# Fewer and reordered semaphore waits in the gated-delta recurrence of a hybrid decoder layer

**Trace summary.** The page is one execution under the profiler, slowest core; times in us unless marked ns, Lnnn a source line. Parts: engine busy times, 40 slices in busy tenths (PEclk is TensorE's granted clock), DMA queues, the critical chain, the costliest instruction groups (busy, mean ns, idle before and its releaser), DMA issues.

```text
span 2857.9 us, 57832 instructions; the slowest of 8 cores (2831.1 to 2857.9 us)
## 1 busy us (share of the span) xinstructions
PE 2609.4 (91%) x18963; PEld 1739.1 (61%) x18963; DVE 1485.4 (52%) x3262; ACT 917.9 (32%) x2487; POOL 331.1 (12%) x278
## 2 busy tenths in 40 slices
PE   5788989999989999989679799999999999999997
PEld 4577767778767777767567544544544454445543
DVE  5666776776766667668455323344234422443245
ACT  5735454565545464455321101200000000000004
POOL 3100000001100001111122100101110111101102
PEclk9999989999989999999868789999999999999999
DMA  9544243244342435554547884656744675467643
GB/s 226 130 77 73 51 74 65 61 68 77 68 67 58 66 56 62 57 68 58 132 136 206 208 153 96 94 64 76 89 52 52 74 89 65 40 74 89 74 43 135
DMA packets 517420, 250.47 MB, mean 88 GB/s; under 512 B 364649, under 2 KB 488453, under 8 KB 513418
## 3 DMA queue, kind: packets, MB, share of 16 engines
q0 software_dynamic: 307152, 105.00, 33.8%
q1 hardware_dynamic: 209838, 140.73, 19.2%
q10 hardware_dynamic: 144, 1.05, 0.1%
HBM read 302.02 MB, written 49.71 MB: 123 GB/s over the span
## 4 chain that ended last, share of the span: by engine, by line
PE 81%; DVE 7%; issue 4%; DMA 4%; ACT 3%; SPq 1%; DVEq 0%; POOL 0%; ACTq 0%; POOLq 0%
PE pb L1351 12%; PE pb L1791 12%; PE pb L1787 12%; PE pb L1800 12%; PE pb L1766 4%; PE pb L1385 4%; PE pb L1303 4%; PE pb L1293 3%; PE pb L1287 2%; DVE tmb L2342 2%; PE pb L1623 1%; PE pb L1517 1%; PE pb L1510 1%; DMA xs<-xin 1%; PE pb L1655 1%
## 5 line engine op out<-in xcount | busy, mean ns | idle before, releaser
L1351 PE MATMUL pb<-hT,w 128*128 128x348 bf16 (+1 forms) x2976 | 521.5, 321 | 34.0 <-DVE K L2345 14.2
L1351 PEld LDWEIGHTS pb<-hT,w 128*128 128x128 bf16 x2976 | 292.0, 101 | 176.5 <-issue 41.2
L2342 DVE TENSOR_TENSOR fft<-sil,pb 128x512 bf16<-128x512 f32 x132 | 73.2, 555 | 605.5 <-PE pb L1791 605.5
L1787 PE MATMUL pb<-h2t,wg 128*128 128x512 bf16 (+1 forms) x2112 | 364.7, 326 | 0.0
L1791 PE MATMUL pb<-h2t,wu 128*128 128x512 bf16 (+1 forms) x2112 | 364.7, 326 | 0.0
L2316 ACT ACTIVATE sil<-pb 128x512 f32<-128x512 f32 x132 | 64.8, 491 | 928.9 <-PE pb L1787 928.9
L1800 PE MATMUL pb<-wd,fft 128*128 128x512 bf16 x1584 | 344.0, 379 | 0.7 <-DVE x L2342 0.7
L2342 DVE TENSOR_TENSOR x<-x,pb 128x512 f32<-128x512 f32 x396 | 269.8, 687 | 70.4 <-PE pb L1800 70.1
L1787 PEld LDWEIGHTS pb<-h2t,wg 128*128 128x128 bf16 x2112 | 179.4, 98 | 168.3
L1791 PEld LDWEIGHTS pb<-h2t,wu 128*128 128x128 bf16 x2112 | 178.9, 98 | 166.1
L1800 PEld LDWEIGHTS pb<-wd,fft 128*128 128x128 bf16 x1584 | 154.5, 98 | 185.3 <-issue 1.6
(11 more groups left out here) (391 smaller groups left out, 3852.5 us busy)
## 6 DMA issues: line engine op xcount, KB each, us to landing
w<-w_in POOLq DMA_DIRECT2D x52, 512.0 KB, 7.3
wg<-w_gate POOLq DMA_DIRECT2D x44, 512.0 KB, 7.3
wu<-w_up POOLq DMA_DIRECT2D x44, 512.0 KB, 9.6
wd<-w_down POOLq DMA_DIRECT2D x11, 2048.0 KB, 21.5
xs<-xin SPq DMA_DIRECT2D x17, 1024.0 KB, 7.9
xs<-xin SPq DMA_DIRECT2D x36, 256.0 KB, 2.9
y<-yb SPq DMA_DIRECT2D x9, 1024.0 KB, 3.9
gbc<-GRd SPq DMA_DIRECT2D x32, 256.0 KB, 4.0
```

The source lines that it names most:

```text
L1351: ins = pe.matmul(b[:, 0:n + 4], W3[:, kc, :], hT3[:, kc, t0:t0 + n + 4], start=(kc == 0), stop=(kc == 15))
L1787: ins = pe.matmul(b[:, 0:n], wg[:, kc, :], H2T3[:, kc, t0:t0 + n], start=(kc == 0), stop=(kc == 15))
L2342: done(dve.tensor_tensor(out, a, b, op), *what)
```

**Timings so far.**

| what | value |
|---|---|
| median of 3 runs | 2863.46 us |
| profiled execution, its own time | 2859.67 us |
| its span (slowest core, core 1) | 2857.9 us |
| spans of the 8 cores | 2831.1 to 2857.9 us |
| granted TensorE clock, by core | 0.943 to 0.952 |
| busy: TensorE, VectorE, ScalarE | 91%, 52%, 32% of the span |
| chain that ended last: TensorE, VectorE, "issue", ScalarE | 81%, 7%, 4%, 3% of the span |
| busy TensorE, VectorE, ScalarE, from 130 to 400 us | 237.94, 183.66, 135.42 us |
| the same, from 700 to 1040 us | 308.12, 225.08, 182.71 us |

**Task.**

```python
def step(S, inp):
    u_i, w_i, qk_i, qd_i, kd_i, gl_i = inp
    v_new = u_i - jnp.einsum('bhcd,bhde->bhce', w_i, S)
    o = jnp.einsum('bhcd,bhde->bhce', qd_i, S) + jnp.einsum('bhij,bhje->bhie', qk_i, v_new)
    S = S * gl_i[..., None, None] + jnp.einsum('bhcd,bhce->bhde', kd_i, v_new)
    return S, o

S, o = lax.scan(step, S0, (u, w, qk, q_dec, k_dec, g_last))
```

**Modification.** No instruction that computes is added, removed or moved. A wait for an event that is the same for several steps is made only at the first of them (`cv`, `kd` every 8 steps; `lv`, `kt`, `vt` every 4). Waits for a buffer's last reader (`ps` of `o` or `upd` in ScalarE's `x`, `ps` of `x` in VectorE's `ks`) and for the state before (`S` in VectorE's `up`) are dropped. TensorE's `up` waits for one of ScalarE's two results, the later one, in place of both. Where other waits are left, the one for the newest result comes last.

```diff
         def ks(u, t):
-            pe.wait_ge(*C.at('cv', u, 0, t // 8))
+            if t % 8 == 0:
+                pe.wait_ge(*C.at('cv', u, 0, t // 8))
             if t > 0:
                 pe.wait_ge(*C.at('S', u, t - 1))
...
         def x(u, t):
+            if t % 4 == 0:
+                pe.wait_ge(*C.at('lv', u, t // 4, 64, 'P'))
             pe.wait_ge(*C.at('ks', u, t))
-            pe.wait_ge(*C.at('lv', u, t // 4, 64, 'P'))
             put(pe.matmul(SC[:, 128:256], tl(PBM, t), RHS[t % 2], start=True, stop=True), 'x', u, t)
 
         def up(u, t):
-            pe.wait_ge(*C.at('xk', u, t))
-            pe.wait_ge(*C.at('kt', u, t // 4))
-            if t >= 8:
-                pe.wait_ge(*C.at('x', u, t))
+            if t % 4 == 0:
+                pe.wait_ge(*C.at('kt', u, t // 4))
+            pe.wait_ge(*C.at('x' if t >= 8 else 'xk', u, t))
             put(pe.matmul(SC[:, 256:384], tl(KTM, t), XK[t % 2], start=True, stop=True), 'upd', u, t)
...
         def x(u, t):
+            if t % 8 == 0:
+                act.wait_ge(*C.at('kd', u, t // 8))
             act.wait_ge(*C.at('ps', 'x', u, t))
-            act.wait_ge(*C.at('kd', u, t // 8))
-            if t >= 2:
-                act.wait_ge(*C.at('ps', 'o' if t >= 10 else 'upd', u, t - 2))
             ps = SC[:, 128:256]
...
         def ks(u, t):
             h = UNITS[u][1]
+            if t % 4 == 0:
+                dve.wait_ge(*C.at('vt', u, t // 4))
             dve.wait_ge(*C.at('ps', 'ks', u, t))
-            dve.wait_ge(*C.at('vt', u, t // 4))
-            if t >= 2:
-                dve.wait_ge(*C.at('ps', 'x', u, t - 2))
-            elif u > 0:
-                dve.wait_ge(*C.at('ps', 'x', u - 1, 15))
             stt(RHS[t % 2], SC[:, 0:128], NEG3[:, t, h:h + 1], tok(u, 1, t), ALU.mult, ALU.add, 'ks', u, t)
 
         def up(u, t):
             h = UNITS[u][1]
-            dve.wait_ge(*C.at('ps', 'upd', u, t))
-            if t > 0:
-                dve.wait_ge(*C.at('S', u, t - 1))
             if t > 8:
                 dve.wait_ge(*C.at('ps', 'o', u, t - 1))
...
             if u == 0 and t % 8 == 0:
                 dve.wait_ge(*C.at('tot', t // 8))
+            dve.wait_ge(*C.at('ps', 'upd', u, t))
             new = SB[(t + 1) % 2]
```

**Effect.** Run time went down by 0.57%.

The changed kernel took 2841.14, 2846.41 and 2848.82 us, beside 2858.72 to 2864.76 us of the kernel before. The ratio is 0.9943, 95% interval 0.9924 to 0.9963: about 16 us less (11 to 22). Three of the six executions of the changed kernel, in which the cores of one or both dies were granted a lower clock, are left out, as is one of the kernel before. Forecast were 2855 us and 8.5 us less: the direction and the range held, the size was half.

What follows compares the result with a forecast made beforehand. TensorE was taken to bound the recurrence, busy 273.55 of 300 us. Stops won 7 us and VectorE's chain 4 us; 11 us less a quarter gave 2863.5 - 8.5 = 2855 us, range 2844 to 2864 us.

Steps and rivals of the forecast that it cites:

- Where the change acts: Recurrence only: TensorE's idle 9%, some 75 of 850 us, or stretches through VectorE or ScalarE; no change after 1040 us.
- The price of a wait on ScalarE: Ahead of ScalarE's instruction: two of three waits, 0.05 to 0.06 us apart, go, winning about 0.11 us a step.
- on VectorE: A step wins about as much as ScalarE's 0.11 us at VectorE's right-hand side, and 0.05 us at its state update.
- The price of a wait on TensorE: At TensorE in each recurrence step: perhaps 0.05 us won where it was already standing.
- 45 x 0.15 = 7 us: At each of TensorE's 45 standstills for the recurrence the late result comes about 0.15 us earlier: 7 us.
- The count of 45 stops: TensorE stood still for the recurrence only 17 + 16 + 12 = 45 times, 52.5 us in all.
- A quarter taken off for stalls met again: A quarter off the 11 us, since a shortened stall is partly met again at the next with another cause.
- VectorE as the chain: Where VectorE is itself the chain: about 350 fewer waits at 0.055 us, 19 us, perhaps a fifth on the chain, 4 us.
- The prediction's own reason for a smaller gain: Waits were passed while the engine was still busy with its instruction before; under 0.2% gained; chance of within 0.2%: 0.32.
- The clock: Recurrence: a denser TensorE granted 0.92, not 0.94, costs 16 us, giving 2871 us; given little, slower by over 0.2%: 0.06.

**Why the time fell by 16 us, and the prediction saw half of it.**

**The main cause.** A wait that is long satisfied still takes 106 ns on TensorE, 69 ns on VectorE and 55 ns on ScalarE, and where it stands behind the wait for the newest result, the result lies there meanwhile. With all waits kept and only their order changed, the recurrence, from the first to the last update matmul, fell from 852.1 us (mean of two traces, 853.2 and 850.9) to 842.9 us; with the whole change it is 838.9 us. Of the 842.9 us, 105.4 were at TensorE's lower clock of 1.2 GHz, hardly less than the 106.2 of the 850.9 us, so the order's gain is not one of the clock. Of the 13.2 us, then, 9.2 are the order, and 4 came with the waits that are no longer made. Of those 4 us, the runs put all on VectorE and ScalarE: with the order right and waits taken away there alone it was 837.8 us, on TensorE alone 842.5 us, a distance of 4.7 us where two traces of one kernel differ by 2.3 and 0.5 us. Three more satisfied waits behind the newest result on TensorE, on top of the whole change, made it 855.9 us, longer than before the change.

**Where the change acts: right.** The prediction said that only TensorE's idle time in the recurrence, or stretches that go through VectorE or ScalarE, could be won, and nothing after 1040 us. In the first trace of either kernel the recurrence took 14.6 us less, and the rest of the span was 1994.4 us before and 1996.7 us after.

**The price of a wait on ScalarE: right; on VectorE: somewhat low.** It was read from three pieces about 0.05 us apart ahead of one ScalarE instruction, two of which went: 0.11 us. The delay from the matmul to ScalarE fell from 207 to 97 ns. VectorE was given the same 0.055 us a wait, and its waits are 69 ns apart.

**The price of a wait on TensorE: the term that was mis-sized.** It was put at "perhaps 0.05". It is 0.106 us: the delay from VectorE's right-hand side (`rhs`) to the solve's matmul (`x`) fell from 221 to 116 ns, that from ScalarE's `xk` to the update's matmul from 219 to 114 ns. Such a wait stood behind the result at every `x`, and at the update in steps 0 to 7 of 16; in steps 8 to 15 the update's newest result was waited for last before the change too. So a stop was worth more than the 0.15 us in the product "45 x 0.15 = 7 us". With the prices of the traces, a stop ahead of `x` is shorter by 2 x 0.069 + 0.106 = 0.24 us, one ahead of the update behind `xk` by 2 x 0.055 + 0.106 = 0.22 us, and one ahead of the next step's first matmul (`ks`), where one or two waits on VectorE no longer stand behind the result, by about 0.10 us; over 17, 12 and 16 stops this is 8.3 us. The 8 stops behind ScalarE's second result, which the count left out, are all in steps 12 to 14 and give 0.11 us each, so the estimate is 9.2 us. The order alone measured 9.2; that they meet to a tenth is luck, as the traces of one kernel differ by 2 us.

**The count of 45 stops: near.** It was read from the steps where TensorE was seen idle. Three more waits of 106 ns ahead of each matmul lengthened the recurrence by 17.1 us, as much as 54 hand-overs out of 384 on the path would.

**A quarter taken off for stalls met again: not borne out.** The estimate of 9.2 us takes nothing off and meets the measured 9.2. TensorE's part of the change alone gave 5.2 us and VectorE's and ScalarE's part alone 7.8 us, together 13.0 us of the 13.2 of the whole change, so neither part used up what the other won.

**VectorE as the chain, put at 4 us: the size came near, the mechanism is not shown.** The prediction had 350 fewer waits at 0.055 us and a fifth of them on the chain. The 4 us beyond the order do come with the waits taken from VectorE and ScalarE. But with the order alone, all waits kept, VectorE was seen to work off its waits while it executed the instruction before: ahead of one right-hand side six waits were passed, from 636.57 to 636.97 us, while the instruction before it ran until 637.10 us, and the right-hand side started at 637.02 us, back to back with it. Added up from the starts of waits and instructions, ScalarE and VectorE stood idle behind satisfied waits ahead of `xk`, `rhs` and the state update for some 25 us a core before, some 2 us with the order alone and some 1 us with the whole change; ahead of VectorE's other instructions another 1 us went. So no more than about 2 of the 4 us can be waits paid by VectorE itself. The prediction's own reason for a smaller gain, that waits are passed while the engine is still busy, is right for these waits; it was wrong for those behind the newest result.

**The clock: named only as a risk, and it went the other way.** A denser TensorE was feared to be granted 0.92 in place of 0.94. The traces of the whole change show less time at the low clock. Busy time in three windows from 420 to 500 us, before the change (on core 1, and after it on core 7: window, length, busy us by engine in the order PE, weight load, DVE, ACT, POOL, then the granted clock):

```profile
420.00:430.00 10.00, 6.15 (x21) 4.48 (x22) 7.12 (x16) 2.35 (x11) 0.00 (x0) 0.55 0.48 115
430.00:470.00 40.00, 40.00 (x402) 33.20 (x400) 22.64 (x57) 18.71 (x51) 3.67 (x3) 0.98 0.27 50
...
480.00:500.00 20.00, 16.81 (x110) 13.07 (x111) 12.89 (x34) 7.60 (x22) 1.63 (x2) 0.74 0.76 112
```

and after it:

```profile
420.00:430.00 10.00, 6.72 (x23) 4.79 (x24) 7.01 (x16) 2.35 (x11) 0.00 (x0) 0.52 0.54 128
430.00:470.00 40.00, 40.00 (x403) 33.43 (x402) 22.79 (x57) 18.92 (x51) 3.68 (x3) 0.99 0.27 47
...
480.00:500.00 20.00, 17.54 (x144) 14.69 (x143) 13.95 (x38) 9.24 (x31) 2.28 (x2) 0.83 0.79 114
```

The granted clock is 0.98 and 0.99 where TensorE is busy for all of 40 us, and 0.55 and 0.52 where it mostly stood for the recurrence. From 480 to 500 us it is 0.74 before and 0.83 after. In the timeline (start us, us, engine, line, tiles; in brackets the idle time before and what ended it) such a place looks like this before:

```profile
421.35 0.76 PE L1510 MATMUL pb<-rhs,pbm 128*128 128x128 f32 x2 [3.67 <-DVE rhs L2345]
422.94 0.77 PE L1517 MATMUL pb<-xk,ktm 128*128 128x128 f32 x2 [0.83 <-ACT xk L2060]
...
425.99 0.77 PE L1510 MATMUL pb<-rhs,pbm 128*128 128x128 f32 x2 [0.85 <-DVE rhs L2345]
427.58 0.77 PE L1517 MATMUL pb<-xk,ktm 128*128 128x128 f32 x2 [0.83 <-ACT xk L2060]
```

and after:

```profile
420.82 0.77 PE L1512 MATMUL pb<-rhs,pbm 128*128 128x128 f32 x2 [3.90 <-DVE rhs L2345]
422.48 0.77 PE L1518 MATMUL pb<-xk,ktm 128*128 128x128 f32 x2 [0.89 <-ACT xk L2060]
...
425.27 0.77 PE L1512 MATMUL pb<-rhs,pbm 128*128 128x128 f32 x2 [0.66 <-DVE rhs L2345]
426.65 0.76 PE L1518 MATMUL pb<-xk,ktm 128*128 128x128 f32 x2 [0.61 <-ACT xk L2060]
```

The last two stops are 0.2 us shorter each; the first two, 3.67 and 0.83 us before, are not. The Trainium skill, page "TensorE: Matmul & The Clock Gate", section "What's actually happening", says that the throttled clock is the default and that activity lifts it; these windows agree, with 0.98 where TensorE was busy throughout and 0.55 where it was busy for 6.15 of 10 us.

Per core, the time at 1.2 GHz from the first to the last update matmul was 111.4 and 106.2 us before, 98.1 and 97.3 us with the change, 105.4 us with the order alone, 102.4 us with waits gone from TensorE besides, and 96.0 us with them gone from VectorE and ScalarE instead. Between the 2200th and the 2400th matmul of that part, for one, it is 10.7 us in both traces of before, 9.4 us with the order alone, and 7.3 and 7.7 us with the change. Some 8 us less than with the order alone, at half the clock, can give up to 4 us, and 4 us is what lies between those kernels. Two estimates of what it did give: the time from one matmul to the next of the same line and tiles is 579.4 us with the order alone and 576.1 us with the change, 3.3 us less; and between cores that run the same kernel (80 cores in ten traces), 1 us more at 1.2 GHz goes with 0.29 us more in the recurrence, which makes 2.3 us of 8. So most of the last 4 us is, by these estimates, time at the low clock that went away. Why it went away is not shown. That shorter stops bring it about is a guess, and one run stands against it: with three more waits ahead of each of its matmuls the recurrence took 855.9 us, longer than before the change, and the time at 1.2 GHz was 103.3 us, less than the 106.2 and 111.4 us of before.

**What stays open.** By the time of whole runs, the mean span of the 8 cores fell 16.4 ± 2.6 us with the change and only 5.8 ± 2.3 us with the order alone, a larger distance than the 4 us in the recurrence. With the order right it fell 7.5 ± 2.8 us with waits gone from TensorE and 13.5 ± 4.0 us with waits gone from VectorE and ScalarE, so it points the same way as the recurrence but is not clear of noise. The slowest core's time with the order alone was 0.1% less, which can't be told from before. So the order's share of 9.2 of 13.2 us is a share of the recurrence, and not of the whole run. Outside the recurrence the traces run from 1994.4 to 2001.5 us, 1994.4 and 2001.2 us for the same kernel before, so a few us there can't be given to anything. Also not shown is why the clock falls at one stop and not at another.

**What to carry to other kernels.**

Put the wait for the result that comes last directly ahead of the instruction, on every engine, and everything long satisfied in front of it: on a chain that goes round three engines this costs nothing and was 9 of 13 us of the recurrence. Waits that stand ahead of the newest result are mostly passed while the engine executes or stands waiting anyway, so taking them away is worth less and should be measured engine by engine: 368 fewer on TensorE were worth 0.4 us here, 566 fewer on VectorE and ScalarE 5 us, most of which came by way of the clock. Don't read a row of "issue" pieces as lost time before the engine's own timeline shows it idle there. Take the price of a wait from the engine in question: two engines differ by a factor of two.

**What the hardware showed that was not expected.**

- A satisfied wait holds TensorE's list for 106 ns, VectorE's for 69 ns and ScalarE's for 55 ns, and three more on TensorE lengthen a prompt hand-over by 317 ns. Their records are 51, 21 and 17 ns long.
- The busy share hid it: TensorE was busy 273.55 and 274.45 of 300 us before and after, with 2522 and 2578 matmuls in the window.
- Satisfied waits can be free: VectorE passed the three waits of `rhs` and three of the instruction after it while it executed `K` until 637.10 us, and started `rhs` at 637.02 us.
- The granted clock moved with the waits: about 98 us at 1.2 GHz per core in the recurrence in place of 106 to 111 us, on two occasions each, and 96.0 us with waits gone from VectorE and ScalarE but not from TensorE. The cause was not found.
